# Attention values as three split fp32r products in a hybrid decoder block on eight cores

## The chip, the cores and the metric

The kernel runs on one Trainium2 chip, on 8 cores that do the same work on different rows, without exchange between them. Each core computes 256 of the 2048 tokens. The metric is the device time of the slowest core in microseconds (us).

## The reference, cut to what matters

One layer: a projection of the normalised tokens, three groups of mixers beside each other (retention, a gated short convolution, and a sparse attention with three branches), an output projection and a feed-forward block. The change lies in two branches of the sparse attention: each query attends to a window of 256 keys, and to 8 selected blocks of 64 keys.

```python
def masked_softmax(scores, mask):
    s = jnp.where(mask, scores.astype(jnp.float32), NEG_INF)
    p = jnp.exp(s - jnp.max(s, axis=-1, keepdims=True)) * mask
    return p / jnp.maximum(jnp.sum(p, axis=-1, keepdims=True), 1e-30)
...
        p = masked_softmax(jnp.einsum('bghqd,bgqkd->bghqk', q_b, k_g), mask)
        return jnp.einsum('bghqk,bgqkd->bghqd', p.astype(v_g.dtype), v_g)
...
    p_win = masked_softmax(jnp.einsum('bghiqk,bgikd->bghiqk', q_win, kw_band), win_mask)
    o_win = jnp.einsum('bghiqk,bgikd->bghiqd', p_win.astype(vw_band.dtype), vw_band).reshape(b, G, hpg, s, d)
```

All of it is float32. Heads are 64 wide; there are 8 query heads in 2 groups of 4, and each group shares one set of keys and values.

## The kernel before

There are three phases, one after the other: `projection_phase` (L124), `mixers_phase` (L1039) and `output_phase` (L1850). Most products run in the fp32r format on split operands: an operand is rounded to a high part, the rest is the low part, and high x high, high x low and low x high are summed. The products of this change are the exception: they are single f32 products.

In the projection, the tokens come in chunks of 256; `take_keys` (L601) and `take_window` (L633) on VectorE bring keys and values from PSUM to SBUF, the values as f32 tiles `v_s` (16 tiles of 128 keys) and `v_w` (4 tiles). A values tile has 66 columns per group: 64 of the head, and ones, so that the product also yields the sum of the probabilities.

In the mixers, the work is cut in four units: two tiles of 128 own queries times two groups, numbered u = 0 to 3, each with four heads side by side (4 x 128 = 512 columns). `Plan` (L930) writes out one list of steps, and every engine walks through this list in order and does its part of each step:

- `maximum` and `row`: TensorE computes scores per head, VectorE reduces their maxima from PSUM (L1548), and the negative maximum goes as one more row into the queries (ScalarE, L1393).
- `scores`: for one tile of 128 keys, TensorE computes transposed scores for 512 columns into one of two PSUM banks (two fp32r products, L1776 and L1778, and a mask product L1781 where there is a mask). ScalarE takes the exponential from the bank into a ring of five f32 tiles `probs` (L1404) and so frees the bank (`score_read`).
- `values`: TensorE multiplies the values tile with the probabilities tile, 66 x 512, and sums over the tiles in one bank (L1811). This ends the use of the probabilities tile (`probs_used`).
- `lift`, `turn`, `post`: ScalarE copies the sum to SBUF, TensorE transposes it, VectorE divides, gates and adds it to `mixed`.
- `compressed`, `weights`, `select`, `selected`: the compressed branch, from which VectorE picks the blocks (L1576 to L1604); TensorE transposes the choice (L1745) and VectorE writes it into the queries (L1558). The maxima of the selected branch wait for this.
- `prep`: retention. `compress`: the compressed keys; its last piece, `convolution` (L1450 to L1465), is the short convolution on VectorE and stands in the lists of units 2 and 3.

A unit has 15 or 16 tiles of the selected branch (keys in later own tiles are left out) and 3 tiles of the window. In the list of a unit the scores of a tile come just ahead of the values of the tile before, and `merge` spreads other steps between them: the next unit's maxima and, in units 0 and 1, the window and compressed branch of unit u + 2. Units 2 and 3 have no window ahead. GpSimd does not walk the list: after rotations for the retention, it normalises the compressed keys and the retention's outputs (L1300 to L1314) and is then idle until the output phase. SyncE issues all DMAs.

Of the kernel before, what the change touches and what calls it, by code (L numbers as in the profile page):

```python
# [88 lines left out]
class Kept:  # L89


    def __init__(self, m, S, ident, conv_y):
# [14 lines left out]
        self.v_s = m.sb("v_s", [P, NT, GROUPS, VROWS])  # L107
        self.ka_w = m.sb("ka_w", [P, GROUPS, WIN_SLOTS * P], F32R)
        self.kb_w = m.sb("kb_w", [P, GROUPS, WIN_SLOTS * P], F32R)
        self.v_w = m.sb("v_w", [P, WIN_SLOTS, GROUPS, VROWS])  # L110
# [13 lines left out]
def projection_phase(nc, a, kept, shared, windows, kv_scratch):  # L124
# [15 lines left out]
    with ExitStack() as stack:  # L140
# [73 lines left out]
        state_used = m.sem("state_used")  # L214
        k_ssq_done = m.sem("k_ssq_done")
# [147 lines left out]
        def _(pool):  # L363
# [53 lines left out]
            link(nc.gpsimd.memset(kept.v_s[:, :, :, HEAD:], 1.0))  # L417
            link(nc.gpsimd.memset(kept.v_w[:, :, :, HEAD:], 1.0))
# [140 lines left out]
        def _(dve):  # L559
# [41 lines left out]
            def take_keys(n):  # L601
# [3 lines left out]
                for j in range(2):  # L605
# [4 lines left out]
                    nc.vector.tensor_scalar(kept.v_s[:, slot, :, 0:HEAD], v, rstd[:, t:t + 1], None, ALU.mult)  # L610
# [22 lines left out]
            def take_window(f):  # L633

                dve.wait_ge(own_sum, f + 1)
                for j in range(2):
# [4 lines left out]
                    nc.vector.tensor_scalar(kept.v_w[:, slot, :, 0:HEAD], v, rstd[:, t:t + 1], None, ALU.mult)  # L641
# [288 lines left out]
class Plan:  # L930
# [7 lines left out]
    def __init__(self, tiles):  # L938
# [14 lines left out]
        for u in range(units):  # L953
            i, g = divmod(u, GROUPS)
            keys = self.key_tiles(u, SLC)
            own = [("scores", u, SLC, keys[0])]
            for before, j in zip(keys, keys[1:]):
                own += [("scores", u, SLC, j), ("values", u, SLC, before)]
            ahead = self.window(u + 2) + self.compressed(u + 2) if u + 2 < units else [("compress", 0, "convolution")]
            ahead = [s for s in ahead if s not in early]  # L960

            self.steps += own[:1]
            if u >= 1:
                self.steps += [("turn", u - 1, SLC), ("post", u - 1, SLC)]
            self.steps += own[1:5]
# [3 lines left out]
            self.steps += merge(own[5:] + [("values", u, SLC, keys[-1]), ("lift", u, SLC)], ahead)  # L969
# [24 lines left out]
        self.probs_by = list(self.probs_n)  # L994

# [43 lines left out]
def mixers_phase(nc, a, kept, windows, kv_scratch, mixed, ahead):  # L1039
# [13 lines left out]
    PR = 5  # L1053
    QH = OWN_TILES * NSA_HEADS

    with ExitStack() as stack:
# [7 lines left out]
        ka_s, kb_s, v_s, ka_w, kb_w, v_w = kept.ka_s, kept.kb_s, kept.v_s, kept.ka_w, kept.kb_w, kept.v_w  # L1064
# [22 lines left out]

        qn = m.sb("qn", [P, QH, HEAD])
        q_pack = m.sb("q_pack", [P, QH, P])
# [101 lines left out]
        probs_used = m.sem("probs_used")  # L1191
        window_read = m.sem("window_read")
# [66 lines left out]
        def _(pool):  # L1259
# [20 lines left out]
            for i in range(OWN_TILES):  # L1280
# [19 lines left out]
            pool.wait_ge(kc_squared, 1)  # L1300
            link(nc.gpsimd.tensor_scalar(kc_mean[:, :], kc_ssq[:, :], 1.0 / HEAD, EPS, ALU.mult, ALU.add))
            nc.gpsimd.tensor_tensor(kc_rstd[:, :], kc_mean[:, :], neg_half[:, 0:GROUPS], ALU.pow)\
                .then_inc(kc_powered, 1)

            for i in range(OWN_TILES):
                pool.wait_ge(o_ready, i + 1)
                nc.gpsimd.tensor_tensor(o_sq[:, :, :], o_ret[:, :, :], o_ret[:, :, :], ALU.mult).then_inc(o_squared, 1)
                pool.wait_ge(o_ssq_ready, i + 1)
                link(nc.gpsimd.tensor_scalar(o_mean[:, :], o_ssq[:, :], 1.0 / HEAD, EPS, ALU.mult, ALU.add))
                link(nc.gpsimd.tensor_tensor(o_rstd[:, :], o_mean[:, :], neg_half[:, 0:RET_HEADS], ALU.pow))  # L1310
                link(nc.gpsimd.tensor_tensor(o_sq[:, :, :], o_ret[:, :, :], bc(o_rstd[:, :], HEAD), ALU.mult))
# [5 lines left out]
        def _(act):  # L1317
            for step in plan.steps:
# [944 lines left out]
```

## Time and profile before

| | |
|---|---|
| three runs, us | 725.15, 727.46, 801.88 |
| median, us | 727.46 |
| profiled execution: span of the slowest core (core 3), us | 724.5 |
| profiled execution: its own time | not listed apart from the three runs |
| spans of the eight cores, us | 714.1 to 724.5 |
| TensorE, VectorE, ScalarE, GpSimd busy, us | 676.0, 318.2, 257.2, 210.1 |

The span goes from the first to the last instruction of a core, so a run's time lies somewhat above it. In the rows, PE is TensorE's matmul, PEld its weight load, DVE VectorE, ACT ScalarE, POOL GpSimd, and L1811 is line 1811 of the kernel. A matmul's duration contains its passage through the array and may contain a wait behind the one before, so that the pace of a run of matmuls is read from starts, not from durations. Both fp32r and f32 matmuls are labelled f32. "x2" joins instructions that follow each other. The granted clock of TensorE stands as a share of 2.4 GHz.

### The profile page before, as it was taken

The numbers are of one execution on the slowest core, as the hardware profiler recorded it, in microseconds if no ns is written. First come the engines' busy times: TensorE is split into PE (matmuls) and PEld (weight loads), VectorE is DVE, ScalarE is ACT, GpSimd is POOL, SyncE is SP. The second block draws the span as 40 slices with busy tenths as digits, with TensorE's granted clock in tenths as the row PEclk, the third lists the DMA queues.
The fourth block names the chain that finished last, engine by engine and source line by source line (L and its number), as shares of the span: only waits on it lengthen the run. The fifth ranks groups of instructions, "written<-read, shape, count | busy, mean of one in ns | idle before, by whom it ended". The sixth has DMA issues, their size and how long they took to land. (4 is left out here: it accounts for less than half of the span.)

```text
span 724.5 us, 9656 instructions; the slowest of 8 cores (714.1 to 724.5 us)
## 1 busy us (share of the span) xinstructions
PE 676.0 (93%) x3920; PEld 559.6 (77%) x3920; DVE 318.2 (44%) x538; ACT 257.2 (35%) x399; POOL 210.1 (29%) x184
## 2 busy tenths in 40 slices
PE   2999999999999999888799999989789999999997
PEld 1898998899899999875454555544579998998996
DVE  4542453243225522254473555660756434334332
ACT  4632233133223621412213434334554334333330
POOL 1753144134422525502000000000205442533522
PEclk9999999999999997987659999999899999999999
DMA  8753441543235755560000000000474655455311
GB/s 245 224 147 94 110 127 43 137 111 83 70 67 147 173 173 143 147 196 37 1 0 1 0 1 1 0 1 0 174 232 159 211 212 175 175 202 186 136 59 58
DMA packets 24684, 80.74 MB, mean 111 GB/s; under 512 B 4000, under 2 KB 8736, under 8 KB 21792
## 3 DMA queue, kind: packets, MB, share of 16 engines
q1 hardware_dynamic: 24640, 80.12, 36.1%
q8 instruction: 31, 0.51, 0.3%
q14 instruction: 13, 0.11, 0.1%
HBM read 76.97 MB, written 3.15 MB: 111 GB/s over the span
## 5 line engine op out<-in xcount | busy, mean ns | idle before, releaser
L1928 POOL TENSOR_TENSOR out_down_lo<-lasting_down_raw,out_down_hi 128x2048 fp32r<-128x2048 f32 x17 | 78.8, 4637 | 285.9 <-ACT out_down_hi L1978 285.9
L2104 PE MATMUL out_up<-out_x2T_hi,out_up_hi 128*128 128x256 f32 x256 | 72.4, 283 | 1.9 <-DVE out_x2T_lo L2047 1.9
L2104 PE MATMUL out_up<-out_x2T_hi,out_up_lo 128*128 128x256 f32 x256 | 72.4, 283 | 0.0
L2104 PE MATMUL out_up<-out_x2T_lo,out_up_hi 128*128 128x256 f32 x256 | 72.4, 283 | 0.0
L1404 ACT ACTIVATE mix_probs<-mix_score 128x512 f32<-128x512 f32 x74 | 43.9, 598 | 75.5 <-PE mix_score L1778 56.2
L1811 PE MATMUL mix_selected<-mix_probs,kept_v_s 128*66 128x512 f32 x124 | 65.2, 609 | 0.0
L1548 DVE TENSOR_REDUCE mix_part_max<-mix_maxima 128x1 f32<-128x512 f32 (+1 forms) x64 | 42.7, 673 | 38.2 <-PE mix_maxima L1734 27.3
L1978 ACT CAST out_down_hi<-lasting_down_raw 128x2048 fp32r<-128x2048 f32 x20 | 38.2, 1910 | 45.8 <-PE out_acc L2086 39.6
L712 PE MATMUL proj_ks<-proj_w_head_hi,proj_xT_hi 128*128 128x256 f32 x192 | 53.7, 279 | 0.0
L712 PE MATMUL proj_ks<-proj_w_head_lo,proj_xT_hi 128*128 128x256 f32 x192 | 53.6, 279 | 0.0
L712 PE MATMUL proj_ks<-proj_w_head_hi,proj_xT_lo 128*128 128x256 f32 x192 | 53.6, 279 | 0.0
L712 PE MATMUL proj_ret<-kept_w_tail_hi,proj_xT_hi 128*128 128x512 f32 x128 | 51.9, 406 | 1.7 <-POOL kept_w_tail_lo L369 1.7
L712 PE MATMUL proj_ret<-kept_w_tail_hi,proj_xT_lo 128*128 128x512 f32 x128 | 51.4, 402 | 0.0
L712 PE MATMUL proj_ret<-kept_w_tail_lo,proj_xT_hi 128*128 128x512 f32 x128 | 51.3, 401 | 0.0
L573 DVE SCALAR_TENSOR_TENSOR proj_xT_lo<-proj_x_raw,proj_gain,proj_xT_hi 128x256 fp32r<-128x256 f32 x64 | 40.2, 694 | 25.3 <-ACT proj_xT_hi L455 25.3
L2104 PEld LDWEIGHTS out_up<-out_x2T_hi,out_up_hi 128*128 128x128 f32 x256 | 49.1, 192 | 2.6 <-issue 2.1
L712 PE MATMUL proj_kv<-proj_xT_hi,proj_w_head_hi 128*128 128x256 f32 x128 | 37.3, 291 | 14.2 <-DVE proj_w_head_lo L565 13.5
L2086 PE MATMUL out_acc<-out_down_hi,out_f_hi 128*128 128x512 f32 x128 | 50.0, 391 | 0.0
L2086 PE MATMUL out_acc<-out_down_lo,out_f_hi 128*128 128x512 f32 x128 | 50.0, 390 | 0.0
L2086 PE MATMUL out_acc<-out_down_hi,out_f_lo 128*128 128x512 f32 x128 | 49.8, 389 | 0.0
L2104 PEld LDWEIGHTS out_up<-out_x2T_lo,out_up_hi 128*128 128x128 f32 x256 | 49.1, 192 | 0.6
L2104 PEld LDWEIGHTS out_up<-out_x2T_hi,out_up_lo 128*128 128x128 f32 x256 | 49.1, 192 | 0.0
(346 smaller groups left out, 1602.4 us busy)
## 6 DMA issues: line engine op xcount, KB each, us to landing
lasting_up_raw<-in_w_up_blocks SPq DMA_DIRECT2D x16, 1024.0 KB, 6.2
lasting_down_raw<-in_w_down SPq DMA_DIRECT2D x16, 1024.0 KB, 5.9
proj_x_raw<-in_x_chunks SPq DMA_DIRECT2D x16, 512.0 KB, 7.4
proj_x_nat<-in_x_rows SPq DMA_DIRECT2D x16, 512.0 KB, 4.5
proj_w_raw<-in_w_blocks SPq DMA_DIRECT2D x14, 512.0 KB, 8.0
cmp_w<-in_cmp_w SPq DMA_DIRECT2D x4, 1024.0 KB, 8.4
lasting_down_raw<-in_w_out SPq DMA_DIRECT2D x4, 1024.0 KB, 7.1
proj_w_late<-in_w_blocks SPq DMA_DIRECT2D x6, 512.0 KB, 6.4
```

The source lines that it names most:

```text
L573: sub = nc.vector.scalar_tensor_tensor(out=x_lo[:, at, c:c + CHUNK], in0=x_raw[:, half, k, :], scalar=gain[:, at:at + 1], in1=x_hi[:, at, ...
L712: mm = nc.tensor.matmul(out, left(k), right(k), start=k == 0 and n == 0, stop=k == KT - 1 and n == len(pairs) - 1)
L1404: ins = nc.scalar.activation(probs[:, p % PR, :], score_ps[n % 2][:, :], ACT.Exp)
L1548: nc.vector.tensor_reduce(dst, bank[:, 0:keys], AX_X, ALU.max).then_inc(maxima_read, 1)
L1811: mm = nc.tensor.matmul(bank[0:VROWS, :], v, probs[:, p % PR, :], start=j == tiles[0], stop=j == tiles[-1])
L1928: return sub(dn_lo[:, d % 2, :, :], dn_raw[:, d % 2, :, :], dn_hi[:, d % 2, :, :].bitcast(F32), ALU.subtract)
L1978: nc.scalar.copy(dn_hi[:, d % 2, :, :], dn_raw[:, d % 2, :, :]).then_inc(dn_hi_done, 1)
L2086: mm = nc.tensor.matmul(acc[t * CB + c][:, :], left[:, k, rows], w[:, d % 2, k, cols], start=first and k == 0 and n == 0, stop=last and k ...
L2104: mm = nc.tensor.matmul(up_ps[n % 2][:, j * T:(j + 1) * T], w[:, n % 2, k, cols], h[:, k, :], start=k == 0 and i == 0, stop=k == KT - 1 an ...
```

## The change

The values are split when they leave PSUM: VectorE writes the rounded high part to `v_s` or `v_w` and, after a wait on its own first write, the low part beside it. The probabilities are split too: ScalarE takes the exponential of a bank twice, first rounded to fp32r (`probs_hi`, a ring of four) and then to f32 (`probs`), and GpSimd subtracts the one from the other into `probs_lo`. TensorE then sums three fp32r products: high values x high probabilities, low values x high probabilities, and, after a wait for GpSimd, high values x low probabilities. The bank of the scores is freed by the second exponential.

In the plan, the values of the selected branch trail the scores by two tiles instead of one; in the window branch all three scores come ahead of the three values. GpSimd now walks the list of steps, and its normalisations take their places in it between the subtractions. The query buffers `qn` and `q_pack` give their space to the new rings, and the scratch space for dynamic DMAs is made smaller.

```diff
--- before.py
+++ after.py
@@ Kept
-        self.v_s = m.sb("v_s", [P, NT, GROUPS, VROWS])
+        self.v_s = m.sb("v_s_hi", [P, NT, GROUPS, VROWS], F32R)
+        self.v_s_lo = m.sb("v_s_lo", [P, NT, GROUPS, VROWS], F32R)
...
-        self.v_w = m.sb("v_w", [P, WIN_SLOTS, GROUPS, VROWS])
+        self.v_w = m.sb("v_w_hi", [P, WIN_SLOTS, GROUPS, VROWS], F32R)
+        self.v_w_lo = m.sb("v_w_lo", [P, WIN_SLOTS, GROUPS, VROWS], F32R)
@@ projection_phase, GpSimd
-            link(nc.gpsimd.memset(kept.v_s[:, :, :, HEAD:], 1.0))
-            link(nc.gpsimd.memset(kept.v_w[:, :, :, HEAD:], 1.0))
+            for hi, lo in ((kept.v_s, kept.v_s_lo), (kept.v_w, kept.v_w_lo)):
+                link(nc.gpsimd.memset(hi[:, :, :, HEAD:].bitcast(F32), 1.0))
+                link(nc.gpsimd.memset(lo[:, :, :, HEAD:].bitcast(F32), 0.0))
@@ projection_phase, VectorE, take_keys (take_window likewise)
-                    nc.vector.tensor_scalar(kept.v_s[:, slot, :, 0:HEAD], v, rstd[:, t:t + 1], None, ALU.mult)
+                    nc.vector.tensor_scalar(kept.v_s[:, slot, :, 0:HEAD], v, rstd[:, t:t + 1], None, ALU.mult)\
+                        .then_inc(v_high, 1)
+                    dve.wait_ge(v_high, t + 1)
+                    nc.vector.scalar_tensor_tensor(
+                        out=kept.v_s_lo[:, slot, :, 0:HEAD], in0=v, scalar=rstd[:, t:t + 1],
+                        in1=kept.v_s[:, slot, :, 0:HEAD].bitcast(F32), op0=ALU.mult, op1=ALU.subtract)
@@ Plan.__init__
-            own = [("scores", u, SLC, keys[0])]
-            for before, j in zip(keys, keys[1:]):
+            own = [("scores", u, SLC, j) for j in keys[:2]]
+            for before, j in zip(keys, keys[2:]):
                 own += [("scores", u, SLC, j), ("values", u, SLC, before)]
+            own.append(("values", u, SLC, keys[-2]))
...
-            self.steps += own[:1]
+            self.steps += own[:2]
             if u >= 1:
                 self.steps += [("turn", u - 1, SLC), ("post", u - 1, SLC)]
-            self.steps += own[1:5]
+            self.steps += own[2:6]
             if u + 1 < units:
                 self.steps += self.select(u + 1)
                 ahead = merge(self.selected_maxima(u + 1), ahead)
-            self.steps += merge(own[5:] + [("values", u, SLC, keys[-1]), ("lift", u, SLC)], ahead)
+            self.steps += merge(own[6:] + [("values", u, SLC, keys[-1]), ("lift", u, SLC)], ahead)
...
+        self.exact_by = [k for k in self.probs_by if k[1] != CMP]
+        self.exact_n = {k: n for n, k in enumerate(self.exact_by)}
@@ Plan.window
-        steps.append(("scores", u, WIN, tiles[0]))
-        for a, b in zip(tiles, tiles[1:]):
-            steps += [("scores", u, WIN, b), ("values", u, WIN, a)]
-        return steps + [("values", u, WIN, tiles[-1]), ("lift", u, WIN), ("turn", u, WIN), ("post", u, WIN)]
+        steps += [("scores", u, WIN, j) for j in tiles]
+        return steps + [("values", u, WIN, j) for j in tiles] + [ ("lift", u, WIN), ("turn", u, WIN), ("post", u, WIN)]
@@ mixers_phase
+    HR = 4
...
-        qn = m.sb("qn", [P, QH, HEAD])
-        q_pack = m.sb("q_pack", [P, QH, P])
+        with ExitStack() as early:
+            inner = Space(nc, early, "queries")
+            qn = inner.sb("qn", [P, QH, HEAD])
+            q_pack = inner.sb("q_pack", [P, QH, P])
+        probs_hi = m.sb("probs_hi", [P, HR, HPG * P], F32R)
+        probs_lo = m.sb("probs_lo", [P, HR, HPG * P], F32R)
@@ mixers_phase, GpSimd (the old steps keep their instructions)
-            pool.wait_ge(kc_squared, 1)
...
-            for i in range(OWN_TILES):
...
+            for step in plan.steps:
+                if step == ("compress", 0, "normalise"):
...
+                elif step[0] == "prep" and step[2] == "read output":
...
+                elif step[0] == "prep" and step[2] == "output sums":
...
+                elif step[0] == "scores" and step[2] != CMP:
+                    x = plan.exact_n[step[1:]]
+                    pool.wait_ge(probs_high, x + 1)
+                    pool.wait_ge(score_read, plan.scores_n[step[1:]] + 1)
+                    nc.gpsimd.tensor_tensor(probs_lo[:, x % HR, :], probs[:, plan.probs_n[step[1:]] % PR, :],
+                                            probs_hi[:, x % HR, :].bitcast(F32), ALU.subtract).then_inc(probs_low, 1)
@@ mixers_phase, ScalarE, "scores"
                     act.wait_ge(score_sum, n + 1)
+                    if step[2] != CMP:
+                        x = plan.exact_n[step[1:]]
+                        if x >= HR:
+                            act.wait_ge(probs_used, plan.values_n[plan.exact_by[x - HR]] + 1)
+                        nc.scalar.activation(probs_hi[:, x % HR, :], score_ps[n % 2][:, :], ACT.Exp)\
+                            .then_inc(probs_high, 1)
                     if p >= PR:
-                        act.wait_ge(probs_used, plan.values_n[plan.probs_by[p - PR]] + 1)
+                        of = plan.probs_by[p - PR]
+                        if of[1] == CMP:
+                            act.wait_ge(probs_used, plan.values_n[of] + 1)
+                        else:
+                            act.wait_ge(probs_low, plan.exact_n[of] + 1)
@@ mixers_phase, TensorE, "values"
-                    pe.wait_ge(score_read, n + 1)
+                    if branch == CMP:
+                        pe.wait_ge(score_read, n + 1)
+                    else:
+                        x = plan.exact_n[u, branch, j]
+                        pe.wait_ge(probs_high, x + 1)
...
-                        mm = nc.tensor.matmul(bank[0:VROWS, :], v, probs[:, p % PR, :],
-                                              start=j == tiles[0], stop=j == tiles[-1])
+                        hi, lo = [t[:, j, g, :] for t in values_of[branch]]
+                        nc.tensor.matmul(bank[0:VROWS, :], hi, probs_hi[:, x % HR, :], start=j == tiles[0], stop=False)
+                        nc.tensor.matmul(bank[0:VROWS, :], lo, probs_hi[:, x % HR, :], start=False, stop=False)
+                        pe.wait_ge(probs_low, x + 1)
+                        mm = nc.tensor.matmul(bank[0:VROWS, :], hi, probs_lo[:, x % HR, :], start=False,
+                                              stop=j == tiles[-1])
                     mm.then_inc(probs_used, 1)
@@ kernel
-    nc = bacc.Bacc("TRN2", target_bir_lowering=False, num_devices=CORES)
+    nc = bacc.Bacc("TRN2", target_bir_lowering=False, num_devices=CORES, dynamic_dma_scratch_size=1024)
```

## Rows read from the trace of the kernel before

**Rows 1.** The page: the span and each engine's busy time, share, instructions.

```profile
span 724.5 us, 9656 instructions; the slowest of 8 cores (714.1 to 724.5 us)
...
PE 676.0 (93%) x3920; PEld 559.6 (77%) x3920; DVE 318.2 (44%) x538; ACT 257.2 (35%) x399; POOL 210.1 (29%) x184
```

**Rows 2.** Busy time of each engine by stage; columns as in the head line.

```profile
core 3: us, PE busy (x) PEld busy (x) DVE busy (x) ACT busy (x) POOL busy (x), PEclk, DMA share, GB/s
343.00:357.00 14.00, 11.10 (x41) 6.22 (x40) 5.28 (x20) 4.25 (x13) 2.55 (x4) 0.74 0.00 1
357.00:376.30 19.30, 16.83 (x51) 11.23 (x52) 14.25 (x32) 2.67 (x10) 0.00 (x0) 0.50 0.00 0
376.30:414.00 37.70, 36.02 (x135) 19.43 (x135) 18.09 (x45) 13.46 (x29) 0.00 (x0) 0.95 0.00 1
414.00:451.30 37.30, 35.35 (x145) 19.02 (x145) 21.47 (x54) 15.38 (x33) 0.00 (x0) 1.00 0.00 1
451.30:481.70 30.40, 27.45 (x94) 13.93 (x94) 19.39 (x43) 10.73 (x19) 0.00 (x0) 1.00 0.00 0
481.70:506.70 25.00, 24.16 (x73) 11.52 (x73) 5.64 (x15) 10.63 (x18) 0.00 (x0) 0.93 0.00 1
```

**Rows 3.** Groups of instructions: values products; exponentials.

```profile
L1811 PE MATMUL mix_selected<-mix_probs,kept_v_s 128*66 128x512 f32 x124 | 65.2, 609 | 0.0
L1404 ACT ACTIVATE mix_probs<-mix_score 128x512 f32<-128x512 f32 x74 | 43.9, 598 | 75.5 <-PE mix_score L1778 56.2 <-PE mix_score L1781 18.8
```

**Rows 4.** Timeline of one tile in unit 3: start, duration, engine, line.

```profile
494.41 0.60 ACT L1404 ACTIVATE mix_probs<-mix_score 128x512 f32<-128x512 f32 x1 [0.73 <-PE mix_score L1778]
...
495.31 0.40 PE L1778 MATMUL mix_score<-mix_qb,kept_kb_s 128*128 128x512 f32 x1
...
495.54 1.02 PE L1811 MATMUL mix_selected<-mix_probs,kept_v_s 128*66 128x512 f32 x2
495.74 0.60 ACT L1404 ACTIVATE mix_probs<-mix_score 128x512 f32<-128x512 f32 x1 [0.73 <-PE mix_score L1778]
```

**Rows 5.** The chain that ended last: 24 output products in a row.

```profile
552.64 5.47 PE out_acc L2086 x24
```

**Rows 6.** Timeline of ScalarE: two exponentials back to back.

```profile
390.14 1.09 ACT L1404 ACTIVATE mix_probs<-mix_score 128x512 f32<-128x512 f32 x2 [1.10 <-PE mix_score L1781]
```

**Rows 7.** GpSimd subtractions: 1024 columns (min/median/max ns); 2048 columns in the timeline.

```profile
L369 POOL TENSOR_TENSOR proj_w_head_lo<-proj_w_raw,proj_w_head_hi x6: 2474/2487/2587, 14.3 to 261.7; 128x1024 fp32r<-128x1024 f32 x6
...
571.41 4.61 POOL L1928 TENSOR_TENSOR out_down_lo<-lasting_down_raw,out_down_hi 128x2048 fp32r<-128x2048 f32 x1 [6.50 <-ACT out_down_hi L1978]
```

**Rows 8.** Waits of the projection: VectorE for GpSimd (total, times, longest).

```profile
DVE proj_k_normed L587 <- POOL proj_k_rstd L382: 59.9, 7, 9.0
```

**Rows 9.** Timeline, unit 1's window beside unit 0's compressed branch.

```profile
350.01 0.59 ACT L1402 COPY mix_probs<-mix_score 128x512 f32<-128x512 f32 x1 [1.10 <-PE mix_score L1766]
...
355.95 0.33 PE L1745 MATMUL mix_front<-lasting_ident,mix_selection 128*128 128x128 f32 x1 [2.46 <-DVE mix_selection L1604]
```

**Rows 10.** Timeline at the start of unit 1: selection ready, its transpose.

```profile
416.66 0.18 DVE L1604 TENSOR_SCALAR mix_selection<-mix_chosen 128x32 f32<-128x32 f32 x1
...
418.60 0.27 PE L1745 MATMUL mix_front<-lasting_ident,mix_selection 128*128 128x128 f32 x1
```

**Rows 11.** Timeline: a VectorE operation beside a GpSimd subtraction, and one alone.

```profile
232.92 2.50 POOL L369 TENSOR_TENSOR proj_w_head_lo<-proj_w_late,proj_w_head_hi 128x1024 fp32r<-128x1024 f32 x1 [10.06 <-ACT proj_w_head_hi L443]
...
233.06 2.90 DVE L681 TENSOR_TENSOR proj_x_raw<-proj_x_raw 128x512 f32<-128x512 f32 x1
...
467.38 0.69 DVE L1452 TENSOR_TENSOR mix_conv_u<-kept_conv_in 128x516 f32<-128x516 f32 x1
```

**Rows 12.** Timeline of unit 2: TensorE's maximum behind the convolution.

```profile
472.69 0.50 PE L1734 MATMUL mix_maxima<-kept_ka_s,consts_qa 96*128 96x512 f32 x1 [1.52 <-DVE mix_part_max L1548]
```

**Rows 13.** Timeline of unit 3: its first exponential and its last copy.

```profile
482.47 0.60 ACT L1404 ACTIVATE mix_probs<-mix_score 128x512 f32<-128x512 f32 x1 [0.28 <-PE mix_score L1778]
...
505.46 0.58 ACT L1387 COPY mix_lifted_selected<-mix_selected 66x512 f32<-66x512 f32 x1 [1.16 <-PE mix_selected L1811]
```

More of the change, by code:

```diff
@@ L214, in projection_phase @@
         state_used = m.sem("state_used")
+        v_high = m.sem("v_high")
         k_ssq_done = m.sem("k_ssq_done")
@@ L640, in take_window @@
                             for s in range(2)]
-                    nc.vector.tensor_scalar(kept.v_w[:, slot, :, 0:HEAD], v, rstd[:, t:t + 1], None, ALU.mult)
+                    nc.vector.tensor_scalar(kept.v_w[:, slot, :, 0:HEAD], v, rstd[:, t:t + 1], None, ALU.mult)\
+                        .then_inc(v_high, 1)
+                    dve.wait_ge(v_high, 2 * NC + slot + 1)
+                    nc.vector.scalar_tensor_tensor(
+                        out=kept.v_w_lo[:, slot, :, 0:HEAD], in0=v, scalar=rstd[:, t:t + 1],
+                        in1=kept.v_w[:, slot, :, 0:HEAD].bitcast(F32), op0=ALU.mult, op1=ALU.subtract)
                     take = nc.vector.tensor_scalar(kw_raw[:, slot * GROUPS:(slot + 1) * GROUPS, :], k,
@@ L1191, in mixers_phase @@
         probs_used = m.sem("probs_used")
+        probs_high = m.sem("probs_high")
+        probs_low = m.sem("probs_low")
         window_read = m.sem("window_read")
@@ new lines, in _ @@
+            for step in plan.steps:
+                if step == ("compress", 0, "normalise"):
+                    pool.wait_ge(kc_squared, 1)
+                    link(nc.gpsimd.tensor_scalar(kc_mean[:, :], kc_ssq[:, :], 1.0 / HEAD, EPS, ALU.mult, ALU.add))
+                    nc.gpsimd.tensor_tensor(kc_rstd[:, :], kc_mean[:, :], neg_half[:, 0:GROUPS], ALU.pow)\
+                        .then_inc(kc_powered, 1)
+                elif step[0] == "prep" and step[2] == "read output":
+                    i = step[1]
+                    pool.wait_ge(o_ready, i + 1)
+                    nc.gpsimd.tensor_tensor(o_sq[:, :, :], o_ret[:, :, :], o_ret[:, :, :], ALU.mult)\
+                        .then_inc(o_squared, 1)
+                elif step[0] == "prep" and step[2] == "output sums":
+                    i = step[1]
+                    pool.wait_ge(o_ssq_ready, i + 1)
+                    link(nc.gpsimd.tensor_scalar(o_mean[:, :], o_ssq[:, :], 1.0 / HEAD, EPS, ALU.mult, ALU.add))
+                    link(nc.gpsimd.tensor_tensor(o_rstd[:, :], o_mean[:, :], neg_half[:, 0:RET_HEADS], ALU.pow))
+                    link(nc.gpsimd.tensor_tensor(o_sq[:, :, :], o_ret[:, :, :], bc(o_rstd[:, :], HEAD), ALU.mult))
+                    pool.wait_ge(gates_ready, i + 1)
+                    nc.gpsimd.tensor_tensor(mixed[:, i, 0:RW], o_sq[:, :, :].rearrange("p h d -> p (h d)"),
+                                            swish[:, i, :], ALU.mult).then_inc(pool_mixed, 1)
+                elif step[0] == "scores" and step[2] != CMP:
[4 more added lines that the diff above has]
+                                            probs_hi[:, x % HR, :].bitcast(F32), ALU.subtract).then_inc(probs_low, 1)
@@ L1802, in _ @@
                                 pe.wait_ge(selected_read, u - 2)
-                    v = {CMP: cmp_v, WIN: v_w[:, j % WIN_SLOTS, :, :], SLC: v_s[:, j, :, :]}[branch][:, g, :]
                     if branch == CMP:
@@ L1806, in _ @@
                         for h in range(HPG):
-                            mm = nc.tensor.matmul(out[:, h, :], probs[:, p % PR, h * P:(h + 1) * P], v,
+                            mm = nc.tensor.matmul(out[:, h, :], probs[:, p % PR, h * P:(h + 1) * P], cmp_v[:, g, :],
                                                   start=h == 0, stop=True, skip_group_check=True)
```

15 lines of the change are left out of this document (2 added, 13 removed).

## The prediction

> **What bounds the kernel now.** I read the page's head first [rows 1]: TensorE is busy 93% of a span of 724.5 us, the other engines under half. The change works in the middle of the kernel, so the stages come next, cut at the starts of the four selected-branch units (head groups u0 to u3) [rows 2]. Before 357 us TensorE waits in chains through VectorE and ScalarE; from 357.0 to 376.3 us VectorE's maxima hold it and the granted clock is 0.50, the lower of its two levels (1.2 of 2.4 GHz). From 376.3 us on the four units take 37.7, 37.3, 30.4 and 25.0 us, TensorE is busy 27.5 of 30.4 us or more of each, ScalarE 10.6 to 15.4 us, and GpSimd nothing at all. So TensorE's queue sets the pace in the units, and chains set it ahead of them. The chain of waits ends in the output products and names no instruction of this stage; what a stage loses or gains still moves everything behind it.
>
> The products in question are 74, one for each exponential of L1404 [rows 3]: 62 of the selected branch and 12 of the windows; an f32 one is two instructions (124 for 62). In u3 nothing else is mixed in, and a tile repeats every 495.74 - 494.41 = 1.33 us [rows 4]. One score pass takes 495.54 - 495.31 = 0.23 us, and there are two, so the f32 values product takes 1.33 - 0.46 = 0.87 us. An fp32r pass of 512 columns is 5.47 / 24 = 0.228 us in the output stage [rows 5].
>
> **What the change takes from TensorE.** Three fp32r products take 3 x 0.228 = 0.68 us, 0.19 less than 0.87 per tile. Over 74 tiles that is 14.1 us, the most that the change can give at full clock: the product's own gain is 1.9% of the time. The third weight load hides beside the passes as the first two do.
>
> In a sentence of its own: the Trainium skill, page "TensorE: Matmul & The Clock Gate", section "Back-to-back issue gap", gives 131 ns as the sustained spacing of 512-column matmuls. By it three passes would take 0.39 us, 74 tiles would gain 35.5 us and the span would fall to 689; the densest run of this trace has 0.228 [rows 5], so the sum does not use it.
>
> **What it adds.** Each of the 74 tiles gets a second exponential and a subtraction on GpSimd.
> - ScalarE: two exponentials back to back last 1.09 us [rows 6], so the second adds 0.49. A tile then needs 1.09 of ScalarE; 16 tiles 17.4 of u3's 25.0 us, and in the others 18 x 0.49 = 8.8 us come on top of 15.4 in 37.3 [rows 2]. It is not the bound, but it is late at the starts.
> - GpSimd: no 512-column subtraction stands in the trace. 1024 columns take 2.49 and 2048 take 4.61 us [rows 7]. Half of the first is 1.25; the line through both gives 2.49 - 2.12/2 = 1.43. I take 1.35 and keep both ends. Against TensorE's need of 5 x 0.228 = 1.14 us in a pure tile GpSimd is now the slowest of the three; against 34 us for 18 tiles (1.9 each) in u0 and u1 it isn't.
> - The third product waits for this subtraction, and everything behind it in TensorE's order waits too: next scores, maxima, the select transpose. The longer trail covers it once the loop runs. The score bank is free only after the second exponential, 0.49 later.
> - VectorE in the projection: 20 more subtractions from PSUM of 128x128, and a wait on its own first product each. I estimate 0.45 us each, 0.9 per chunk: hidden, since VectorE idles there 59.9 us in 7 waits for GpSimd's roots [rows 8]. Uncovered it would be 9 us; below nothing it can't be.
> - The two extra memsets, the smaller DMA scratch and GpSimd's order in step with the plan: no row shows a cost, the engine idles there; I take 0, up to 1 us if a normalisation stands behind a window subtraction.
>
> **Stage by stage.**
> - Windows, before 357 us: TensorE's products are not what is late. ScalarE's copy of the compressed weights at 350.01 now has four more exponentials ahead of it (one for the first tile, one for the second, two for the third, whose scores move ahead), 4 x 0.49 = 1.96 us less some of the 1.10 it idled [rows 9]: I take 1.5. TensorE waited 2.46 us for the end of that chain [rows 9], so this counts in full. Unit 0's window chain has one exponential in the way, 0.5. Sum +2.0 (0 to +5).
> - u0: -18 x 0.19 = -3.4. At the start the third tile's scores wait for the first's second exponential, and the first two values products for GpSimd; the select transpose comes about 1.0 us later with one more score tile (0.46) done, so +0.5. In u1 that transpose stood 418.60 - 416.84 = 1.76 us behind its input [rows 10], so it can be earlier or later without a VectorE wait. The clock is 0.50 as u0 begins; with gaps in the first products I let the rise come later, +1.3 (0 to +2). Sum -1.6.
> - u1: -3.4 + 0.5 = -2.9.
> - u2: -16 x 0.19 = -3.0, start +0.5, and the convolution. A VectorE operation with both inputs in SBUF is held while GpSimd subtracts: 2.90 us beside a subtraction of 2.50, where one of that size takes 0.69 [rows 11]. The convolution has six such operations in u2, and TensorE already waited 1.52 us for the maxima behind it [rows 12]. At up to 1.35 each this is 0 to 8 us; while TensorE stands still GpSimd runs dry, so I take +2.0. Sum -0.5.
> - u3: GpSimd is the bound. First exponential at 482.47, the pair done 1.09 later, a hop of 0.05, 16 x 1.35 = 21.6, some 2.5 for the second convolution's operations taking turns with it, and 0.3 for the last product: 508.0, where the last product now ends just before the copy at 505.46 [rows 13]. Sum +2.6 (0 to +5.5).
>
> The Trainium skill, page "SBUF — State Buffer", section "Who interferes with whom", says that such a VectorE instruction and a reading GpSimd one exclude each other for the whole instruction, whoever starts first. This trace agrees (2.90 us); by it 1.35 is the most that one operation waits, and u2's bound would be the 8 us above.
>
> Sum: +2.0 - 1.6 - 2.9 - 0.5 + 2.6 = -0.4 us. The profiled execution's span is 724.5, so 724.1 after. Its own time is not listed apart from the runs; the median of the runs shown is 3.0 above the span, so 727.1.
>
> **Rivals.**
> - All of the gain arrives. For it: u0 and u1 are TensorE's (35.35 of 37.3 us), ScalarE and GpSimd have room there. Against it: the windows aren't, and u3 has 1.33 per tile against GpSimd's 1.25 to 1.43. 727.5 - 14.1 = 713.4, just inside 2%.
> - Slower: GpSimd becomes the bound of every unit. A subtraction with a VectorE operation of 0.69 before it makes 2.0 us per tile. With 2 us to start, u0 and u1 take 38 (+0.5 each), u2 34 (+3.6), u3 34 where 23.8 were (+10.3), the windows +2.0 + 6 x 0.65 = +5.9: 748.3. It passes the 2% mark from about 1.9 per tile. For it: the 2.90 row. Against it: maxima reduce from PSUM, and only some nine VectorE operations of a unit have two SBUF inputs.
> - The clock falls to its lower level in u2 and u3, as in 357 to 376 where TensorE waited for VectorE. TensorE would need 2.28 us for a tile and u3 some 37 us: +13 there, +9 in u2, +20 in all: 747. Against it: at the lower level the queue is full again, and so it was when the clock came back in u0 [rows 2].
> - The products don't get shorter (two instructions each for fp32r as well): 74 x (6 x 0.435 - 0.87) = 129 us more. The output products, fp32r too, are one instruction of 0.228 each; I give it 1 in 100.
>
> **How the numbers follow.** My forecast, gain eaten by starts, windows and GpSimd: 0.70, at 719 to 736. All of the gain: 0.14. GpSimd the bound: 0.10. Clock: 0.05; not shorter: 0.01. Two per cent of 727.5 is 14.5 us, about what a measurement of this kernel can tell from no change. Under 712.9 needs more than the whole gain: 0.04 out of the second case. Over 742.0: 0.06 of GpSimd's case, and of the last two 0.05, so 0.11 together; 0.85 between. The range 715 to 742 leaves about 0.2 out and takes in the windows' and u3's upper ends.
>
> **What would show it.** Right: values products as three groups of 74 at 0.23 apart, second exponentials 0.49 behind the first, GpSimd busy some 100 us between 327 and 508, u0 and u1 each 1.5 to 3 us shorter, u3 longer, its tiles 1.3 to 1.5 us apart with TensorE waiting for GpSimd. Wrong: subtractions under 1.14 or over 1.6 us; u3 shorter; a granted clock of 0.5 inside u1 to u3; TensorE waiting in the projection for VectorE.

## The result, and the profile after

The changed kernel is slower: ratio to the kernel before 1.0191 (95% interval 1.0164 to 1.0218), about 13.9 us on 726. Its median is 745.88 us; two of its four runs were disturbed, and the ratio leaves those out. The profiled execution took 739.76 us with a span of 737.9 (core 4), against 724.5 before [rows 1]. The page of the changed kernel, its span and busy times:

```profile
span 737.9 us, 10049 instructions; the slowest of 8 cores (724.0 to 737.9 us)
...
PE 675.4 (92%) x3994; PEld 572.5 (78%) x3994; DVE 346.8 (47%) x558; ACT 292.2 (40%) x473; POOL 307.5 (42%) x260
```

TensorE's busy time hardly moved (676.0 before); ScalarE has 35 us more and GpSimd 97. What grew is TensorE's idle time. The busy time by stage on core 4, cut as [rows 2] (the columns are those of the first line; u0 begins at 376.3, u1 at 415.1, u2 at 454.1, u3 at 492.4):

```profile
core 4: us, PE busy (x) PEld busy (x) DVE busy (x) ACT busy (x) POOL busy (x), PEclk, DMA share, GB/s
...
357.00:376.30 19.30, 16.84 (x51) 11.21 (x51) 14.25 (x32) 2.67 (x10) 0.00 (x0) 0.50 0.00 0
376.30:415.10 38.80, 34.56 (x153) 21.97 (x153) 21.87 (x46) 22.67 (x49) 22.91 (x18) 0.92 0.00 1
415.10:454.10 39.00, 33.62 (x163) 21.36 (x163) 23.82 (x52) 23.39 (x50) 23.06 (x18) 1.00 0.00 1
454.10:492.40 38.30, 28.36 (x110) 17.90 (x110) 26.77 (x44) 18.29 (x35) 21.03 (x16) 0.87 0.00 1
492.40:518.00 25.60, 23.25 (x87) 12.92 (x88) 13.61 (x14) 18.30 (x34) 21.90 (x16) 0.93 0.00 1
```

u2 went from 30.4 to 38.3 us with TensorE busy for only 28.4 of them, VectorE's busy time there rose from 19.4 to 26.8 although it got no new work, and the clock fell. Cores differ by some us in when they reach the mixers, so the table below takes each stage as the median over the eight cores, from ScalarE's copy of a unit's maxima (L1393 before, L1427 after) to that of the next unit, u3 to its last copy; "windows" runs from unit 0's window row to its selected row. In the windows the eight cores of the changed kernel lie between 47.2 and 51.6 us, so that 1 or 2 us between two medians of that column say little.

| us | windows | u0 | u1 | u2 | u3 | ratio to before (95%) |
|---|---|---|---|---|---|---|
| before | 48.5 | 38.4 | 36.6 | 30.4 | 24.5 | 1 |
| changed | 50.3 | 39.0 | 39.0 | 36.7 | 25.2 | 1.0191 (1.0164 to 1.0218) |
| convolution once | 48.8 | 39.1 | 39.0 | 28.3 | 25.2 | 1.0034 (1.0012 to 1.0057) |
| bank freed early | 50.3 | 37.4 | 36.9 | 36.1 | 25.3 | 1.0123 (1.0087 to 1.0158) |
| no subtractions | 48.8 | 38.6 | 37.9 | 30.0 | 23.6 | 1.0040 (1.0026 to 1.0053) |
| before, new order alone | 48.6 | 37.6 | 36.5 | 30.7 | 24.5 | 1.0004 (0.9987 to 1.0022) |
| ring of six | 50.1 | 37.6 | 37.2 | 36.2 | 25.7 | 1.0090 (1.0056 to 1.0124) |
| ring, convolution once | 49.2 | 37.5 | 37.2 | 28.3 | 25.5 | 0.9997 (0.9976 to 1.0019) |
| ring, once, bank early | 49.7 | 37.3 | 37.0 | 28.0 | 25.4 | 0.9977 (0.9961 to 0.9992) |
| before, convolution once | 48.2 | 38.4 | 36.6 | 28.6 | 22.9 | 0.9937 (0.9916 to 0.9959) |
| ring, once, u3 on VectorE | 49.4 | 37.6 | 37.3 | 28.3 | 22.7 | 0.9959 (0.9934 to 0.9984) |
| ring, once, all on VectorE | 48.5 | 43.0 | 42.2 | 30.8 | 23.5 | 1.0143 (1.0112 to 1.0174) |
| all mended parts | 50.7 | 36.5 | 37.0 | 27.9 | 22.6 | 0.9957 (0.9940 to 0.9974) |
| ring, once, no subtractions | 50.4 | 36.9 | 35.5 | 28.6 | 21.9 | 0.9953 (0.9926 to 0.9980) |

The new operations have the durations that were forecast. Groups of instructions (busy, mean ns of one; idle time before them and what ended it):

```profile
L1347 POOL TENSOR_TENSOR mix_probs_lo<-mix_probs,mix_probs_hi 128x512 fp32r<-128x512 f32 x74 | 96.4, 1319 | 80.3 <-ACT mix_probs L1448 79.5
L1437 ACT ACTIVATE mix_probs_hi<-mix_score 128x512 fp32r<-128x512 f32 x74 | 44.4, 601 | 51.0 <-PE mix_score L1822 32.2 <-PE mix_score L1825 10.3 <-PE mix_selected L1862 8.1
```

The last entry of the second line is new: ScalarE waits 8.1 us for values products (L1862). Where u2's time goes is seen on two engines. VectorE's timeline there (start, duration):

```profile
472.50 0.76 DVE L1496 TENSOR_TENSOR mix_conv_u<-kept_conv_in 128x516 f32<-128x516 f32 x1
473.29 1.15 DVE L1498 TENSOR_SCALAR mix_conv_u<-mix_conv_u,kept_conv_flag 128x4 f32<-128x4 f32 x1
474.47 1.33 DVE L1502 TENSOR_SCALAR mix_conv_sum<-mix_conv_u,kept_conv_taps 128x256 f32<-128x256 f32 x1
475.84 1.90 DVE L1505 SCALAR_TENSOR_TENSOR mix_conv_sum<-mix_conv_u,kept_conv_taps,mix_conv_sum 128x256 f32<-128x256 f32 x2
477.77 1.24 DVE L1502 TENSOR_SCALAR mix_conv_sum<-mix_conv_u,kept_conv_taps 128x256 f32<-128x256 f32 x1
...
480.09 0.69 DVE L1508 TENSOR_TENSOR lasting_conv_y<-mix_conv_sum,kept_conv_in 128x512 f32<-128x512 f32 x1
480.81 1.29 DVE L1592 TENSOR_REDUCE mix_part_max<-mix_maxima 128x1 f32<-128x512 f32 x2
```

The convolution lasts 8.3 us (472.50 to 480.78). A tensor_scalar of four columns takes 1.15 us. GpSimd subtracts beside it until 478.9:

```profile
470.02 6.91 POOL L1347 TENSOR_TENSOR mix_probs_lo<-mix_probs,mix_probs_hi 128x512 fp32r<-128x512 f32 x5 [0.42 <-ACT mix_probs L1448]
477.37 1.49 POOL L1347 TENSOR_TENSOR mix_probs_lo<-mix_probs,mix_probs_hi 128x512 fp32r<-128x512 f32 x1 [0.43 <-ACT mix_probs L1448]
```

The maxima (L1592) stand behind the convolution, and TensorE's timeline shows who waits:

```profile
475.42 0.40 PE L1822 MATMUL mix_score<-mix_qb,kept_kb_s 128*128 128x512 f32 x1
481.56 0.80 PE L1778 MATMUL mix_maxima<-kept_ka_s,consts_qa 96*128 96x512 f32 x1 [5.74 <-DVE mix_part_max L1592]
482.15 0.63 PE L1859 MATMUL mix_selected<-mix_probs_hi,kept_v_s_hi 128*66 128x512 f32 x1
482.58 0.63 PE L1860 MATMUL mix_selected<-mix_probs_hi,kept_v_s_lo 128*66 128x512 f32 x1
...
488.26 0.39 PE L1860 MATMUL mix_selected<-mix_probs_hi,kept_v_s_lo 128*66 128x512 f32 x1
488.49 0.40 PE L1862 MATMUL mix_selected<-mix_probs_lo,kept_v_s_hi 128*66 128x512 f32 x1
```

TensorE stands still for 5.74 us (1.52 before [rows 12]) and then issues its matmuls 0.43 us apart in place of 0.23, until 488. The windows view names the clock: the lower of its two levels after the stall. All eight cores have this stop (5.73 or 5.74 us) and the slower pace behind it, for 3.3 to 6.4 us; it lasts longest on core 4, whose u2 of 38.3 us therefore lies above the median of 36.7.

```profile
476.00:481.50 5.50, 0.00 (x0) 0.00 (x0) 5.29 (x8) 0.94 (x2) 2.42 (x2) 0.67 0.01 1
481.50:488.00 6.50, 6.44 (x16) 4.07 (x17) 2.68 (x5) 1.33 (x3) 1.28 (x1) 0.50 0.01 3
488.00:492.40 4.40, 3.36 (x15) 1.83 (x13) 1.73 (x4) 1.45 (x4) 1.30 (x1) 0.99 0.00 0
```

In u0 and u1 there is no such stall but many short ones. One of them in u0, ScalarE and TensorE together:

```profile
395.19 0.41 PE L1822 MATMUL mix_score<-mix_qb,kept_kb_s 128*128 128x512 f32 x1
...
396.14 0.39 PE L1862 MATMUL mix_selected<-mix_probs_lo,kept_v_s_hi 128*66 128x512 f32 x1
...
396.63 0.60 ACT L1437 ACTIVATE mix_probs_hi<-mix_score 128x512 fp32r<-128x512 f32 x1 [1.83 <-PE mix_selected L1862]
...
397.77 0.50 PE L1820 MATMUL mix_score<-consts_qa,kept_ka_s 97*128 97x512 f32 x1 [0.54 <-ACT mix_probs L1448]
```

The scores were ready from the product at 395.19, but ScalarE waited until 396.63 for a values product to give back one of four tiles of high probabilities. The bank came late, and TensorE waited for it.

### The profile page after: what moved, and what is told of

Read it like the earlier page. It is cut to its first block and busy times, and to the rows that moved or that the text cites. A ratio compares the mean times of both kernels' runs of the same rounds, so it can differ in the third digit from the quotient of the medians.

```text
span 737.9 us, 10049 instructions; the slowest of 8 cores (724.0 to 737.9 us)
## 1 busy us (share of the span) xinstructions
PE 675.4 (92%) x3994; PEld 572.5 (78%) x3994; DVE 346.8 (47%) x558; ACT 292.2 (40%) x473; POOL 307.5 (42%) x260
## 5 line engine op out<-in xcount | busy, mean ns | idle before, releaser
L1347 POOL TENSOR_TENSOR mix_probs_lo<-mix_probs,mix_probs_hi 128x512 fp32r<-128x512 f32 x74 | 96.4, 1319 | 80.3 <-ACT mix_probs L1448 79.5
L1437 ACT ACTIVATE mix_probs_hi<-mix_score 128x512 fp32r<-128x512 f32 x74 | 44.4, 601 | 51.0 <-PE mix_score L1822 32.2
L1592 DVE TENSOR_REDUCE mix_part_max<-mix_maxima 128x1 f32<-128x512 f32 (+1 forms) x64 | 42.5, 673 | 39.8 <-PE mix_maxima L1778 30.3
L2109 DVE TENSOR_SCALAR out_relu<-out_up 128x512 f32<-128x512 f32 x16 | 11.1, 692 | 86.7 <-PE out_up L2155 86.7
L577 DVE SCALAR_TENSOR_TENSOR proj_xT_lo<-proj_x_raw,proj_gain,proj_xT_hi 128x256 fp32r<-128x256 f32 x64 | 38.2, 663 | 25.2 <-ACT proj_xT_hi L459 25.2
```

What stands on the lines that cost most here:

```text
L577: sub = nc.vector.scalar_tensor_tensor(out=x_lo[:, at, c:c + CHUNK], in0=x_raw[:, half, k, :], scalar=gain[:, at:at + 1], in1=x_hi[:, at, ...
L1347: nc.gpsimd.tensor_tensor(probs_lo[:, x % HR, :], probs[:, plan.probs_n[step[1:]] % PR, :], probs_hi[:, x % HR, :].bitcast(F32), ALU.subtr ...
L1437: nc.scalar.activation(probs_hi[:, x % HR, :], score_ps[n % 2][:, :], ACT.Exp)\
L1592: nc.vector.tensor_reduce(dst, bank[:, 0:keys], AX_X, ALU.max).then_inc(maxima_read, 1)
L2109: nc.vector.tensor_scalar(relu[:, :, :], ps, 0.0, None, ALU.max).then_inc(relu_done, 1)
```

## The experiments

The runs fell on different chips. The kernel before ran beside them on each (726.3, 727.2, 732.0 and 726.3 us), so ratios are compared, and stages from the profiles.

**The convolution once.** Units 2 and 3 both list the whole convolution, in the kernel before as well.

```diff
-            ahead = ... if u + 2 < units else [("compress", 0, "convolution")]
+            ahead = ... if u + 2 < units else []
+            if u == units - 1:
+                ahead = [("compress", 0, "convolution")]
```

> The changed kernel with the convolution issued once, in the list of unit 3 (the changed kernel and the one before issue the same convolution in the lists of units 2 and 3; the output stays the same). Theory A (in unit 2 the convolution's VectorE operations are held by GpSimd's subtractions, the maxima queue behind them, TensorE stands for 5.7 us and then runs at the lower clock): unit 2 falls from 36.7 us (median of the cores) to 28 to 30 and its granted clock stays at 1.00, the whole time falls by 6 to 9 us to 731 to 734. Rival B (the second exponential's hold on the score banks and GpSimd's chain set the pace of unit 2, and the convolution only fills time that is lost anyway): unit 2 falls by no more than the 1.5 us that TensorE waited there before the change, the time by 0 to 2 us. Unit 3 stays within 0.5 us in both.

Measured: u2 36.7 to 28.3 us, all other units unchanged: theory A. The ratio fell from 1.0191 to 1.0034, 11.4 us and more than the 6 to 9 expected; 8.4 lie in u2, and 1.5 in the windows, where no step was changed. Unit 2 on the slowest core runs at the full clock again:

```profile
452.90:481.20 28.30, 25.24 (x110) 16.15 (x110) 17.88 (x35) 18.36 (x35) 20.63 (x16) 1.00 0.00 1
```

**No subtractions.** GpSimd's instruction and the wait for it are taken out, so the result lacks the low part of the probabilities.

```diff
-                        pe.wait_ge(probs_low, x + 1)
-                        mm = nc.tensor.matmul(bank[0:VROWS, :], hi, probs_lo[:, x % HR, :], ...
+                        mm = nc.tensor.matmul(bank[0:VROWS, :], hi, probs_hi[:, x % HR, :], ...
```

> The changed kernel without the subtractions: GpSimd issues none, and the third product reads the high probabilities again, so that TensorE's work and both exponentials stay; the low part of the probabilities is left out of the result. Theory A (what GpSimd holds costs most of the loss): unit 2 falls by 6 to 8 us to 29 to 31, unit 3 by 2 to 3, units 0 and 1 by 0.5 to 1.5 each (the selection's VectorE operations are no longer held, no third product waits), 10 to 13 us in all, 727 to 730. Rival B (ScalarE's second exponential and the bank's hold are the cause): 2 to 4 us, 736 to 738.

Measured: u2 30.0 and ratio 1.0040, as theory A says; u1 37.9 too, while u0 (38.6) and u3 (23.6) fell by 0.4 and 1.6, a little less than expected. The convolution still stands in u2 here, and its operations are short again (VectorE's timeline of this run):

```profile
466.72 0.69 DVE L1486 TENSOR_TENSOR mix_conv_u<-kept_conv_in 128x516 f32<-128x516 f32 x1
467.44 0.23 DVE L1488 TENSOR_SCALAR mix_conv_u<-mix_conv_u,kept_conv_flag 128x4 f32<-128x4 f32 x1
467.71 0.35 DVE L1492 TENSOR_SCALAR mix_conv_sum<-mix_conv_u,kept_conv_taps 128x256 f32<-128x256 f32 x1
...
470.57 0.69 DVE L1498 TENSOR_TENSOR lasting_conv_y<-mix_conv_sum,kept_conv_in 128x512 f32<-128x512 f32 x1
```

The convolution lasts 4.54 us in place of 8.28, and TensorE's stop behind it 1.99 in place of 5.73: both differ by 3.74. So neither the convolution nor the subtractions cost u2 much alone: 30.0 with the first, 28.3 with the second, 36.7 with both. (Neither of the two stands in u2 of the last run below: 28.6.)

**The kernel before with one convolution**, the measure for what the double one cost without the change (the same edit).

> The kernel before with the convolution issued once, in unit 3: the measure for what the doubled convolution cost without the change. Unit 2 falls by the 1.5 us of its one wait, from 30.4 to 28.9, all else stays: 1 to 2 us less than before. Theory A says so because nothing held the convolution there; if it fell by more than 4 us the convolution itself, and not its meeting with GpSimd, would be the cost.

Measured: u2 30.4 to 28.6 as expected, and u3 24.5 to 22.9, which was not: 0.9937 in all. Before, u3's first 5.3 us ran at a granted clock of 0.68 on the slowest core; without the convolution and its wait in u2 the clock of u3's first five is 1.00 (windows views, first the kernel before, then this run):

```profile
481.70:487.00 5.30, 5.27 (x15) 2.75 (x16) 3.89 (x11) 2.29 (x4) 0.00 (x0) 0.68 0.00 0
```

```profile
478.50:483.50 5.00, 4.85 (x20) 2.47 (x20) 3.51 (x10) 2.71 (x6) 0.00 (x0) 1.00 0.01 3
```

**The order alone.** The kernel before with values trailing by two tiles and three window scores ahead, f32 products, `PR = 8`, and the smaller DMA scratch space, which makes the room.

> The kernel before with the changed order alone: values trail by two tiles, all three window scores ahead of the three values, f32 products, one exponential, eight probability tiles in place of five. If the order by itself costs (theory E: window scores and maxima move, TensorE meets banks that are not free): 2 to 4 us more than before. If it costs nothing (theories A and C): within 1 us of before, windows stage and units within 0.5 us each.

Measured: 1.0004, units within 0.8 us, u0 being 0.8 shorter. The order by itself, with eight tiles of probabilities, is not the cause.

**The bank freed early.**

```diff
-                        nc.scalar.activation(probs_hi[...], score_ps[n % 2][:, :], ACT.Exp).then_inc(probs_high, 1)
...
-                        ins = nc.scalar.activation(probs[...], score_ps[n % 2][:, :], ACT.Exp)
-                    ins.then_inc(score_read, 1)
+                        nc.scalar.activation(probs[...], score_ps[n % 2][:, :], ACT.Exp).then_inc(score_read, 1)
...
+                        act.wait_ge(score_read, n + 1)
+                        nc.scalar.copy(probs_hi[...], probs[...]).then_inc(probs_high, 1)
```

> The changed kernel with the f32 exponential first, which frees the score bank, and the high part as a rounding copy of it from SBUF on ScalarE, in place of a second exponential from the bank. Theory C (in units 0 and 1 the gain of the products is eaten because a bank is freed 0.49 us later, TensorE waits there three times each for it): units 0 and 1 lose 1 to 1.5 us each of their 39.0, the starts of units 2 and 3 0.4 each, 3 to 4 us in all, about 736. Rival D (the late bank only shows a ScalarE that is too full in these stretches, and its two operations per tile cost the same from SBUF): within 1 us of the changed kernel, the waits stay and name the exponential or the lift instead.

Measured: u0 37.4, u1 36.9, ratio 1.0123. The fall of 1.6 and 2.1 us is a little more than theory C's 1 to 1.5, and the edit does two things: the bank is free after one exponential, and it is free before ScalarE waits for a tile of the ring. The next run takes these apart.

**The ring of six.** Six high tiles, four f32 and four low ones, the last freed by a wait of GpSimd's own.

```diff
-    PR = 5
-    HR = 4
+    PR = 4
+    HR = 6
+    LR = 4
```

> The changed kernel with six tiles of high probabilities in place of four (the f32 tiles four in place of five, the low ones four and freed by a wait on GpSimd of its own). Counted in the list of steps, eight exponentials, four each in units 0 and 1, need a ring tile that is freed by a values product which stands behind their own scores in TensorE's order; the profile shows ScalarE waiting for such a product three times in each of these units, 4.0 and 4.2 us, while TensorE waits for the bank. Theory F (this ring holds the banks in units 0 and 1, so it is what the SBUF copy of the earlier run got round): units 0 and 1 fall by 1.5 to 2.2 us each from 39.0, units 2 and 3 stay, the time falls by 3 to 4.5 us. Theory C (the bank is late by the second exponential's 0.49 us alone): less than 0.5 us in each unit.

Measured: u0 37.6 and u1 37.2, within 0.3 us of the early bank, so theory F: the ring, and not the second exponential. The ratio is 1.0090; it fell by 7 us, the medians of the stages by 3.4 together, and the time is that of the slowest core, which in the changed kernel lay above the median in u2 (38.3) and in the windows (51.6). ScalarE's waits in u1, first of the changed kernel (415 to 454 us), then of this run:

```profile
ACT mix_probs_hi L1437 <- PE mix_score L1822: 6.5, 9, 2.2
ACT mix_probs_hi L1437 <- PE mix_selected L1862: 4.2, 3, 2.5
```

```profile
ACT mix_probs_hi L1440 <- PE mix_score L1825: 9.1, 10, 2.1
ACT consts_qa L1430 <- PE mix_score L1800: 3.1, 2, 2.3
ACT mix_cmp_weights L1415 <- DVE mix_cmp_neg_max L1582: 1.5, 1, 1.5
```

The wait for values products is gone; ScalarE waits for scores, as it should.

**Ring and convolution together, then with the early bank.**

> The ring of six and the convolution once, in unit 3. If the two causes lie in separate stages: units 0 and 1 as in the ring run (37 each under theory F), unit 2 at 28.3, the sum of both gains, 11 + 3.5 us less than the changed kernel: 724 to 726, at the time of the kernel before. If one cause hides the other: no better than 727.

> As the run before it, and the bank freed by the f32 exponential with the high part copied from SBUF. Theory F: within 1 us of the run with ring and convolution alone (the second exponential's hold is worth little once the ring is wide enough, and the copy brings the high part 0.6 us later). Theory C beside F: another 1 to 3 us less, waits of TensorE for the bank gone from units 0 and 1.

Measured: 0.9997 with u1 37.2 and u2 28.3, the sum of both gains. The early bank adds 0.2 us in each of u0 and u1; its ratio of 0.9977 overlaps with that of the run without it, as theory F says.

**Unit 3's subtractions on VectorE**, the convolution in nine separate steps between its tiles. The condition takes 19 of the 74: u3's 16 tiles and the three of its window, which run in u1.

> The kernel with ring and single convolution, and in unit 3 alone the subtractions on VectorE in place of GpSimd; the convolution's nine operations stand one by one between unit 3's tiles. Theory A (unit 3 is held by GpSimd's 1.3 us per tile, and what is left of the loss there is that): unit 3 falls from 25.4 to 22.9 to 23.6 us, as in the kernel before with one convolution, the time by 2 to 2.5 us. Rival (TensorE's start and the clock set unit 3): within 0.5 us of 25.4. The other units stay.

Measured: u3 25.5 to 22.7, ratio 0.9959: theory A. The edit does two things, as the convolution is cut in pieces too. The two runs without subtractions keep it whole and have u3 at 23.6 (25.2 with them) and, with the ring of six, at 21.9 (25.5 with them), so the pieces are not needed to explain the gain. TensorE's weight loads for the third product waited 6.8 us for GpSimd in u3 of the changed kernel and wait 0.9 us for VectorE here:

```profile
PEld mix_selected L1862 <- POOL mix_probs_lo L1347: 6.8, 13, 0.8
```

```profile
PEld mix_selected L1885 <- DVE mix_probs_lo L1233: 0.9, 2, 0.5
```

**All subtractions on VectorE.**

> As the run before it, with all 74 subtractions on VectorE, so that GpSimd issues none. Theory G (what still holds units 0 to 2 above their forecast is GpSimd beside VectorE: selections of 0.2 us held for 1 us, third products late): unit 1 falls from 37.2 to about 36, unit 2 from 28.3 to about 27, unit 3 to 23 or so, 5 us in all. Rival H (VectorE becomes the late engine: 18 subtractions of 0.68 us on top of the 21 us that it is busy in a unit of 37, maxima and subtractions queue behind each other): units 0 and 1 gain 1 to 4 us each, unit 2 as much, the time ends above the run before it.

Measured: u0 43.0, u1 42.2, u2 30.8, ratio 1.0143: rival H, and u0 and u1 grew by 5 us where it expected 1 to 4. On the slowest core VectorE is busy 31.03 of u1's 41.00 us. TensorE's longest waits there are 1.8 us for the compressed weights, 1.6 for the queries with the selection and 0.8 for maxima:

```profile
423.80:464.80 41.00, 34.20 (x163) 21.28 (x163) 31.03 (x70) 23.30 (x49) 0.00 (x0) 1.00 0.00 1
```

**All mended parts, and the ring without subtractions.**

> All the mended parts together: convolution once and in pieces in unit 3, high ring of six, bank freed by the f32 exponential with the high part copied from SBUF, unit 3's subtractions on VectorE. If the gains add (unit 2 28.0, unit 1 37.0, unit 3 22.7): 0.993 to 0.995 of the kernel before, as good as the kernel before with one convolution (0.9937) and no better: the split product is then worth nothing here even with its costs mended. If the split product pays once they are gone: under 0.991.

> The kernel with ring and single convolution, without the subtractions: the third product reads the high probabilities again, and the low part of the probabilities is left out of the result. It asks what keeps unit 1 at 37.2 us where the products' gain should have brought it to 36.6 - 3.4 = 33.2 and the start back to some 34. Theory G (GpSimd's holds on the selection and the late third products): unit 1 falls by 1 to 1.5 us, unit 2 by 1 to 1.5, unit 3 to 23. Rival (ScalarE's two exponentials and the chains at the unit's ends): unit 1 falls by less than 0.5.

Measured: 0.9957, faster than both kernels, but no better than the kernel before with one convolution (0.9937; the two intervals overlap): the split products are worth nothing here that can be seen. Without subtractions (the result lacks the low part again) u1 falls by 1.7 us to 35.5, theory G; unit 2 does not follow in the median (28.6). Six cores have a clock of 0.94 there and take 28.6 us; the two that keep 1.00 take 27.1, the fall that theory G expected. What TensorE itself saves is read from u1 of the kernel before with one convolution and of the changed one with ring and single convolution, in this order:

```profile
413.27:449.88 36.61, 35.34 (x145) 19.02 (x145) 20.86 (x51) 14.73 (x31) 0.00 (x0) 1.00 0.00 1
```

```profile
413.78:451.03 37.25, 33.44 (x163) 21.30 (x163) 23.43 (x52) 23.30 (x49) 22.98 (x18) 1.00 0.00 1
```

TensorE's busy time falls by 1.9 us over 18 tiles, 0.11 per tile, and its idle time rises from 1.3 to 3.8 us. The waits for the longer chains took what the products gave.

## Why the prediction was wrong, by its own steps

The likeliest case, no change at 727.1 us (719 to 736), missed. The ratio of 1.0191 makes 741.4 of the 727.46 that the prediction started from, the upper end of what it left open (715 to 742), and the median of 745.88 lies beyond it. The terms against the stage medians:

- **u2 (-0.5 forecast, +6.3 measured): the step that failed.** The term was the convolution: "0 to 8 us; while TensorE stands still GpSimd runs dry, so I take +2.0". It came on top of what the convolution costs before, 1.8 us (30.4 to 28.6). Beside the subtractions it costs 8.4 (36.7 to 28.3), so the term was 6.6 and not 2.0. The mechanism was named, its size was not. Three things were missed, and the products' gain besides:
  - I counted six operations with two inputs in SBUF, but the tensor_scalar operations are held too: 0.23 to 1.15 us, 0.35 to 1.33 and 1.24. These three make 2.8 of the 3.7 us by which the convolution grew. The Trainium skill, page "SBUF — State Buffer", section "Who interferes with whom", lists `tensor_scalar` among the operations that can take the shared ports; the trace agrees, and the maxima's reductions, which that section exempts on this chip, keep their 0.69 us.
  - GpSimd ran dry only late: the scores already issued fed it until 478.9, 3 us into the stop, and only the last three operations went unheld.
  - The stall has an after-effect. The term was priced at full clock, and from 481.56 to 487.94 TensorE issued every 0.43 us. At 0.23 these 6.4 us would be 3.4, so about 3 us of the loss on core 4, and 1.5 to 2.2 on the other cores with their 3.3 to 4.7 us (estimates from these spacings). The clock was a rival at 5 in 100, also from TensorE waiting for VectorE, but priced for all of u2 and u3 at +20 us.
  - The rest of u2's miss is the products' own gain. Of the 2.5 us forecast (3.0 less 0.5 for the start) 0.3 came, 28.6 to 28.3 with one convolution on both sides.
- **u0 and u1 (-1.6 and -2.9 forecast; +0.6 and +2.4 measured).** The +0.5 for the starts left out that a ring of four is too small where window tiles and the unit's own tiles are open together; the list of steps shows up to six. That cost 1.4 and 1.8 us. In u1 the selection is held as well: its last operation (L1604 in [rows 10]) takes 0.18 us before and 1.18 after, and TensorE waited 0.95 us where I had found 1.76 us of slack. Ring and subtractions together are 2.1 of the 2.2 us by which u0 missed (39.0 to 36.9 in the last run) and 3.5 of u1's 5.3; the rest of u1's is not taken apart. Of the product's gain only 0.11 of the 0.19 per tile shows in TensorE's busy time there; the 0.19 came from the pure tiles of u3.
- **u3 (+2.6 forecast, +0.7 measured).** GpSimd is the bound, as forecast: its move to VectorE gave 2.7 us. Two sizes were off. The 2.5 us for the convolution's turns fell on VectorE, for which nobody waits there, not on GpSimd (16 subtractions in 21.9 us, 1.37 each). And the unit before was itself slowed by its clock: against 22.9 us without the double convolution, GpSimd's version with 25.2 is 2.3 longer. That the measured +0.7 lies inside the forecast's 0 to +5.5 is in part luck.
- **Windows (+2.0 forecast, +1.8 measured)** is not settled: the run with one convolution has the same steps there and takes 48.8 us, 0.3 more than before, the last run takes 50.4 without subtractions, and TensorE's wait for the selection rose only from 2.46 to 2.76.
- **Right:** the subtraction (1.35 forecast, 1.32 measured), values products about 0.23 apart, second exponentials 0.49 behind the first, GpSimd busy 96 us with them; the projection, where VectorE still waited 55.1 us for GpSimd's roots (59.9 before) and hid the new subtractions.

Of the rivals, GpSimd did not become the bound of every unit: it was busy 23 of 39 us in u0 and u1.

What stays open: why the clock in u2 of the last run is 0.94 on six cores with nothing on GpSimd, and which of the short waits at a unit's ends (the compressed weights 0.9 us, the lift of the window 0.7, the selection 0.9 in u1) would go with another order; that was not tried.

## What to carry to other kernels

Price a stall of TensorE twice: the time that it stands, and the time that may follow at the lower clock (here 5.7 us standing and 3 to 6 us at 0.43 us per product, on every core). Before work goes to GpSimd, list every VectorE operation beside it that works on SBUF alone, with one input or two (both kinds were held here), and what queues behind each; and before values trail further, count the tiles open at once in the order as written against the smallest ring. In this kernel a gain of 0.1 us per tile on the busiest engine did not cover what these cost together.

## What the hardware showed that was not expected

- A VectorE tensor_scalar of 4 columns took 1.15 us, one of 32 columns 1.18 to 1.20 and one of 256 columns 1.33 beside GpSimd's subtractions of 1.29, where they take 0.23, 0.18 and 0.35 alone: 0.9 to 1.0 us more at each of these sizes.
- Six of the eight cores of the kernel before spend 24.4 to 24.5 us in u3, the other two 22.9; with one convolution, and so without the stop of 1.5 us in the middle of u2, all eight spend 22.9. On the slowest core the granted clock at u3's start was 0.68 with the stop, although it had been 1.00 in between, and 1.00 without. The stop alone does not decide it: the two cores with 22.9 (0 and 4) had it too, 1.52 us, and kept 1.00. What ties the two was not tried.
